# A hybrid attention layer: the stick-breaking projections move from the projection stage to the dilated stage, one mask product in four moves to Pool, and the weights of the last stage load earlier

## What was changed

Four things are changed at once. (1) The projection stage makes only q, k and v of the dilated heads, and stores the normalised, transposed tokens `hT` to DRAM. Its order has more streams, x has four buffers instead of three, the rotary buffers three instead of two, the copy of the turned q and k moves from DVE to ACT, and only three of the six blocks of `w_in` are loaded at the start. (2) The dilated stage loads `hT` again and makes the 96 stick-breaking products (8 matmuls of 512 columns each) between its own; its partial sums are evacuated per unit (256 queries) instead of per group (512), and V has one buffer for each dilation instead of two. (3) The mask product of every fourth unit is made by Pool. (4) In the last quarter of the dilated stage the first keys, queries and feed-forward weights of the last stage are loaded, and the scaled `w_out` is made by Pool.

```diff
 def proj_streams():
...
-        d_out.append((("qtc", b), 0.7, [("qt", b)]))
-        vs.append((("vs", 16 * G + b % 4), 1.8, [("hc", b)]))
-        a_out.append((("vc", b), 0.6, [("vs", 16 * G + b % 4), ("vo", b - 2)]))
+        a_t.append((("qtc", b), 1.02, [("qt", b)]))
+        vs.append((("vs", b), 1.8, [("hc", b)]))
+        a_v.append((("vc", b), 0.6, [("vs", b), ("vo", b - 2)]))
         vo.append((("vo", b), 2.5, [("vc", b)]))
         if b % 4 == 3:
-            for kind, n in SBP:
-                m = 16 * G + 4 + (n if kind == "kq" else 8 + n)
-                vs.append((("vs", m), 1.8, [("hc", b)]))
...
+            ho.append((("ho", G), 5.0, [("hc", b)]))
...
 def pool_proj(e, K):
-    for j in range(6):
-        e.dma_start(out=K.W[j][:], in_=...).then_inc(K.s_w[j], 16)
+    pool_ident(e, K)
+    for j in range(3):
+        weights(j)
     pool_consts(e, K)
...
         if kind == "tab":
+            if 2 <= n < 5:
+                weights(n + 1)
...
+        else:
+            e.wait_ge(K.s_hc, 4 * n + 4)
+            e.dma_start(out=K.h_d[n], in_=K.hT[n % 2][:]).then_inc(K.s_ho[n % 2], 16)
...
 def dil_streams():
...
+        S.append((("S", u), 0.3, [("ex", u - 2)]))
+        ex.append((("ex", u), 0.08 + 0.9 * f, [("S", u), through(u - 4)]))
+        if u % 4 == 3:
+            mp.append((("mp", u), 0.1 + 2.0 * f, [("ex", u)]))
+        else:
+            mk.append((("mk", u), 0.05 + 0.64 * f, [("ex", u)]))
+        first = a["kb"] == 0
+        PV.append((("PV", u), 0.42, [("mp" if u % 4 == 3 else "mk", u), ("vl", 3 * p + k)] + ([freed_by(u - 2)] if first else [])))
+        if not a["last"]:
+            PV.append((("PX", CROSS.index(u)), 0.15, [freed_by(u - 1)]))
...
+    for G in range(8):
+        hl.append((("hl", G), 6.0, [("vs", 12 * (G - 1) - 1)]))
+        for n in range(12):
+            m = 12 * G + n
+            vs.append((("vs", m), 1.8, [("hl", G)]))
+            needs = [("vs", m), ("ko", 8 * G + n - 4) if n < 8 else ("so", G - 2)]
+            if n % 2 == 0:
+                a_out.append((("oa", m // 2), 0.6, needs))
+            else:
+                d_out.append((("od_", m // 2), 0.7, needs))
...
+    early = [("S", 3 * PAIR_UNITS - 1), ("ko", 63), ("so", 7)]
+    pf.append((("pf", 0), 4.0, early))
+    for c in range(8):
+        pf.append((("pf", 1 + c), 6.0, early[:1] + [("ws", c - 2)]))
+        ws.append((("ws", c), 3.1, [("pf", 1 + c)]))
+    ring.append((("rg", 0), 2.0, early[:1]))
+    return {"PE": [PV, S, vs], "ACT": [a_ev, a_rec, a_out, ex], "DVE": [d_ev, d_div, d_out, mk], "POOL": [ring, mp, ws],
+            "SP": [vl, od, hl, ko, so, pf]}
...
 def pool_dil(e, K):
     e.memset(K.ones[:], 1.0).then_inc(K.s_ones, 1)
+    e.wait_ge(K.s_wcol, 16)
+    for kind, n in DIL.turns["POOL"]:
+        if kind == "rg":
+            e.wait_ge(K.s_sc, 3 * PAIR_UNITS)
+            for k in range(3):
+                pool_weights(e, K, k)
+        elif kind == "mp":
+            w = unit_width(n)
+            e.wait_ge(K.s_ex, n + 1)
+            e.tensor_tensor(out=K.P[n % 4][:, :, 0:w], in0=K.P[n % 4][:, :, 0:w],
+                            in1=K.dm[:, 0:w].unsqueeze(1).to_broadcast([128, 2, w]), op=ALU.mult).then_inc(K.s_mp, 1)
+        else:
+            e.wait_ge(K.s_wf[n % 2], 16 * (n // 2 + 1))
+            e.tensor_scalar(out=K.Wo[:, n, :], in0=K.xr[n % 2][:], scalar1=K.wcol[:, n:n + 1], scalar2=None,
+                            op0=ALU.mult).then_inc(K.s_wo, 1)
```

More of the change, by code:

```diff
@@ L121, in __init__, with pool_ident @@
         self.length = max(free.values())
+def pool_ident(e, K):
+    e.memset(K.ident[:], 1.0).then_inc(K.s_fill, 1)
+    e.wait_ge(K.s_fill, 1)
+    e.affine_select(out=K.ident[:], in_=K.ident[:], pattern=[[-1, 128]], base=0, channel_multiplier=1,
+                    compare_op=ALU.is_equal, fill=0.0).then_inc(K.s_fill, 1)
+    e.wait_ge(K.s_fill, 2)
+    e.drain().then_inc(K.s_ident, 1)
 def pool_consts(e, K):
-    n = 0
-    for t in (K.ident, K.tri, K.sl, K.mk, K.dm):
+    n = 2
+    for t in (K.tri, K.sl, K.mk, K.dm):
         e.memset(t[:], 1.0).then_inc(K.s_fill, 1)
@@ L205, in proj_streams @@
[L205 to L215, removed]
+            ho.append((("ho", G), 5.0, [("hc", b)]))
+    return {"PE": [nt, qt, qk, vs], "ACT": [a_norm, a_qk, a_h, a_qsq, a_t, a_v, a_sq],
+            "DVE": [d_norm, d_qk, d_sum, d_rot], "POOL": [rope, rot],
+            "SP": [xl, rl, vo, ho]}
@@ L285, in pe_proj @@
         else:
-            G, k = divmod(n, 16)
-            h = K.hT[G % 2]
             bank_free(step)
-            e.wait_ge(K.s_hc, 4 * G + min(k, 3) + 1)
-            if G == 0 and k in (0, 4, 8, 12):
-                e.wait_ge(K.s_w[{0: 2, 4: 4, 8: 3, 12: 5}[k]], 16)
+            e.wait_ge(K.s_hc, n + 1)
+            if n == 0:
+                e.wait_ge(K.s_w[2], 16)
             for c in range(8):
[L293 to L300, removed]
-            m.then_inc(K.s_vs, 1)
[L304 to L319, removed]
+                m = e.matmul(K.banks[PROJ.bank[step]], lhsT=K.hT[n // 4 % 2][:, c, sl(n % 4, 128)], rhs=K.W[2][:, c, :],
+                             start=(c == 0), stop=(c == 7))
+            m.then_inc(K.s_vs, 1)
 def act_proj(e, K):
@@ L464, in sp_proj @@
         if kind == "xl":
[L465 to L467 removed]
+            if n >= 4:
+                e.wait_ge(K.s_hn, n - 3)
+            e.dma_start(out=K.xs[n % 4][:], in_=K.x_d[sl(n, 128), :]).then_inc(K.s_x[n % 4], 16)
             if n == 0:
@@ L492, in sp_proj @@
-    for k in range(4):
-        e.wait_ge(K.s_ko[k], 16 * 16)
+        else:
+            e.wait_ge(K.s_hc, 4 * n + 4)
+            e.dma_start(out=K.h_d[n], in_=K.hT[n % 2][:]).then_inc(K.s_ho[n % 2], 16)
     for k in range(2):
         e.wait_ge(K.s_vo[k], 16 * 16)
-        e.wait_ge(K.s_so[k], 16 * 4)
-def dil_units():
-    units, groups = [], []
-    for p in range(4):
-        for r in (16, 4, 1):
-            nb = NB // r
-            for c in range(r):
-                for kb in range(0, nb, 2):
-                    g = len(groups) if kb % 4 == 0 and (r < 16 or c % 2 == 0) else len(groups) - 1
-                    if g == len(groups):
-                        groups.append(dict(p=p, r=r, c=c, q0=kb))
-                    units.append(dict(p=p, r=r, c=c, kb=kb, g=g, last=kb + 2 == nb))
-                    groups[g]["end"] = len(units) - 1
-    return units, groups
@@ L520 @@
-UNITS, GROUPS = dil_units()
-CPS = [g for g, a in enumerate(GROUPS) if a["r"] == 16]
-ADS = [g for g, a in enumerate(GROUPS) if a["r"] != 16]
-FINAL = [g for g, a in enumerate(GROUPS) if a["r"] == 1]
+        e.wait_ge(K.s_ho[k], 16 * 4)
+UNITS = [dict(p=p, r=r, c=c, kb=kb, last=kb + 2 == NB // r)
+         for p in range(4) for r in (16, 4, 1) for c in range(r) for kb in range(0, NB // r, 2)]
+CPS = [u for u, a in enumerate(UNITS) if a["r"] == 16]
+ADS = [u for u, a in enumerate(UNITS) if a["r"] != 16]
@@ L526, in unit_width, with freed_by, through, last_of @@
+FINAL = [u for u, a in enumerate(UNITS) if a["r"] == 1 and a["kb"] % 4 == 2]
+CROSS = [u for u, a in enumerate(UNITS) if not a["last"]]
+PAIR_UNITS = len(UNITS) // 4
 def unit_width(u):
     return 384 if UNITS[u]["last"] else 512
+def freed_by(u):
+    if u < 0:
+        return ("cp", -1)
+    return ("cp", CPS.index(u)) if UNITS[u]["r"] == 16 else ("ad", ADS.index(u))
+def through(u):
+    if u < 0 or UNITS[u]["last"]:
+        return ("PV", u)
+    return ("PX", CROSS.index(u))
+def last_of(p, k):
+    return max((u for u, a in enumerate(UNITS) if a["p"] == p and a["r"] == (16, 4, 1)[k]), default=-1)
@@ L530, in dil_streams @@
 def dil_streams():
-    S, PV, ex, mk, a_ev, d_ev, vl, od = ([] for _ in range(8))
+    S, PV, vs, ex, mk, a_ev, d_ev, a_rec, d_div, a_out, d_out = ([] for _ in range(11))
+    mp = []
+    vl, od, hl, ko, so, pf, ring, ws = ([] for _ in range(8))
     for p in range(4):
         for k in range(3):
-            prev = max(u for u, a in enumerate(UNITS) if a["p"] == p - 2 and a["r"] == (16, 4, 1)[k]) if p >= 2 else -1
-            vl.append((("vl", 3 * p + k), 6.0, [("PV", prev)]))
+            vl.append((("vl", 3 * p + k), 6.0, [("PV", last_of(p - 1, k))]))
@@ L538, in dil_streams @@
         k = (16, 4, 1).index(a["r"])
-        S.append((("S", u), 0.35, [("ex", u - 2)]))
-        ex.append((("ex", u), 0.08 + 0.9 * f, [("S", u), ("PV", u - 4)]))
-        mk.append((("mk", u), 0.05 + 0.64 * f, [("ex", u)]))
-        crosses = a["kb"] % 4 == 2 and not a["last"]
-        PV.append((("PV", u), 0.75, [("mk", u), ("vl", 3 * a["p"] + k), freed_by(a["g"] + crosses - 2)]))
-    for g, a in enumerate(GROUPS):
-        end = ("PV", a["end"])
-        p = a["p"]
+        p = a["p"]
+        S.append((("S", u), 0.3, [("ex", u - 2)]))
@@ L558, in dil_streams @@
-    return {"PE": [PV, S], "ACT": [a_ev, ex], "DVE": [d_ev, mk], "SP": [vl, od]}
-def freed_by(g):
-    if g < 0:
-        return ("cp", -1)
-    return ("cp", CPS.index(g)) if GROUPS[g]["r"] == 16 else ("ad", ADS.index(g))
```

(182 more changed lines are left out.)

258 lines of the change are left out of this document (101 added, 157 removed).

## What the kernel has to compute

```python
S, D, HEAD_DIM, D_FF = 4096, 1024, 64, 2816              # batch 8, one layer
DILATED_PAIRS = ((128, 1), (512, 4), (2048, 16))         # (window, dilation)
h = rmsnorm(x, attn_norm_w)
proj = h @ w_in                       # 6 x 512 columns: qa, ka, va, qs, ksb, vs
qa, ka = rope(rmsnorm(qa per head)), rope(rmsnorm(ka per head))
o_dil = sum over DILATED_PAIRS of banded softmax attention (every r-th key),
        merged by their softmax denominators            # 8 heads, uses qa, ka, va
o_sb = stick_breaking(qs, ksb, vs)                       # 8 heads, sigmoid breaks
x = x + concat(rmsnorm(o_dil), rmsnorm(o_sb)) @ w_out
h = rmsnorm(x, ffn_norm_w)
x = x + (silu(h @ w_gate) * (h @ w_up)) @ w_down
```

## The kernel as it stood

| | |
|---|---|
| time, median of 3 runs | 2697.64 us (2696.77 to 2698.85) |
| the profiled execution: its own time / its span | 2697.41 us / 2695.8 us (core 5) |
| spans of the 8 cores | 2669.8 to 2695.8 us |
| busy over the span: PE, DVE, ACT, POOL | 88%, 73%, 71%, 11% |
| PE busy / granted clock, 500 to 600 us | 80.70 of 100 us / 0.67 |
| PE busy / granted clock, 1200 to 1300 us | 99.26 of 100 us / 1.00 |
| Pool's half of a rotary product (L456), 128x512 f32 | 64 of them, mean 2047 ns |

### One profiled run, no edit

The page is one execution under the profiler, slowest core; times in us unless marked ns, Lnnn a source line. Parts: engine busy times, 40 slices in busy tenths (PEclk is TensorE's granted clock), DMA queues, the critical chain, the costliest instruction groups (busy, mean ns, idle before and its releaser), DMA issues.

```text
span 2695.8 us, 46622 instructions; the slowest of 8 cores (2669.8 to 2695.8 us)
## 1 busy us (share of the span) xinstructions
PE 2365.1 (88%) x13168; PEld 985.6 (37%) x13168; DVE 1957.3 (73%) x2870; ACT 1926.9 (71%) x2689; POOL 289.1 (11%) x307
## 2 busy tenths in 40 slices
PE   1899899787872778999989988999999999999999
PEld 0344444444440233333333333333333333333443
DVE  0866754566775877898788888888888888887522
ACT  1444332688773777979978988898899889899352
POOL 2534332000003000000000000000000000000010
PEclk9999999666675788999999999999999999999999
DMA  8222221411005368635732654364356356446473
GB/s 150 81 89 88 79 79 49 134 48 48 17 15 150 108 137 176 126 117 136 135 102 96 130 126 90 103 129 124 98 121 118 100 146 124 102 101 114 128 141 86
DMA packets 140277, 285.75 MB, mean 106 GB/s; under 512 B 32384, under 2 KB 71424, under 8 KB 140032
## 3 DMA queue, kind: packets, MB, share of 16 engines
q0 software_dynamic: 34432, 104.35, 23.8%
q1 hardware_dynamic: 105600, 178.43, 20.7%
HBM read 328.34 MB, written 58.72 MB: 144 GB/s over the span
## 4 chain that ended last, share of the span: by engine, by line
PE 64%; issue 9%; DVE 8%; ACT 8%; DMA 5%; POOL 4%; POOLq 2%; DVEq 0%; SPq 0%; ACTq 0%; another core or an unknown queue 0%
PE pb L962 19%; PE pb L976 11%; PE pb L887 5%; PE pb L916 5%; PE pb L300 4%; PE pb L902 4%; PE pb L900 4%; PE pb L940 3%; POOL t L456 3%; PE pb L622 2%; ACT P L652 2%; PE pb L281 2%; PE pb L606 2%; POOLq L150 2%; PE pb L609 2%
## 5 line engine op out<-in xcount | busy, mean ns | idle before, releaser
L962 PE MATMUL pb<-h2T,ring 128*128 128x512 bf16 x2816 | 678.6, 382 | 12.4 <-DMA ring<-wgu 6.8
L1009 ACT ACTIVATE E<-pb 128x1024 bf16<-128x1024 f32 (+1 forms) x576 | 562.1, 976 | 129.8 <-PE pb L887 89.4
L962 PEld LDWEIGHTS pb<-h2T,ring 128*128 128x128 bf16 x2816 | 252.4, 98 | 355.2 <-issue 96.6
L1124 DVE TENSOR_TENSOR E<-E,X 128x2048 bf16<-128x2048 bf16 x256 | 312.6, 1221 | 57.2 <-ACT X L1020 55.4
L976 PE MATMUL pb<-Wd,actT 128*128 128x512 bf16 x1408 | 337.5, 384 | 6.8 <-DVE actT L1171 6.8
L1020 ACT ACTIVATE X<-pb 128x1024 bf16<-128x1024 f32 (+1 forms) x288 | 281.4, 977 | 85.1 <-PE pb L902 79.3
L1243 POOL DMA_DIRECT2D ring<-wgu x176 | 93.3, 530 | 2025.7 <-PE pb L962 1679.9
L1014 ACT ACTIVATE sp<-sp 128x1024 bf16<-128x1024 bf16 (+1 forms) x288 | 291.0, 1014 | 10.2 <-DVE sp L1114 9.5
L887 PE MATMUL pb<-q,kv 64*128 64x512 bf16 (+1 forms) x1152 | 225.2, 386 | 68.8 <-DMA q<-qs 35.3
L1087 DVE TENSOR_SCALAR E<-E 128x2048 bf16<-128x2048 bf16 (+1 forms) x288 | 191.9, 666 | 68.0 <-ACT E L1009 67.5
L1114 DVE TENSOR_TENSOR sp<-E 128x1024 bf16<-128x1024 bf16 (+1 forms) x288 | 190.2, 660 | 47.1 <-DVE E L1107 34.7
(11 more groups left out here) (94 smaller groups left out, 3230.9 us busy)
## 6 DMA issues: line engine op xcount, KB each, us to landing
ring<-wgu POOLq DMA_DIRECT2D x176, 512.0 KB, 6.1
kv<-kv SPq DMA_DIRECT2D x144, 256.0 KB, 3.2
xs<-x SPq DMA_DIRECT2D x32, 512.0 KB, 3.7
xr<-x SPq DMA_DIRECT2D x32, 512.0 KB, 4.1
x<-xr SPq DMA_DIRECT2D x32, 512.0 KB, 2.9
xy<-x SPq DMA_DIRECT2D x32, 512.0 KB, 3.5
out<-xy SPq DMA_DIRECT2D x32, 512.0 KB, 2.8
V<-vdil SPq DMA_DIRECT2D x8, 1024.0 KB, 6.5
```

The lines of the kernel that those rows point to most:

```text
L962: m = e.matmul(K.banks[MIX.bank[(kind, n)]], lhsT=K.ring[n % 3][:, c, sl(1 if up else 0, 128)], rhs=K.h2T[t % 2][:, c, :], start=(c == 0), ...
L1009: e.activation(out=K.E[i % 4][:, par, :, seen(i)], in_=K.pb[0][:].rearrange("p (h t) -> p h t", h=2)[:, :, seen(i)], func=AF.Exp).then_inc ...
L1124: a = e.tensor_tensor(out=ei[:].rearrange("p r h t -> p r (h t)"), in0=ei[:].rearrange("p r h t -> p r (h t)"), in1=K.X[n % 2][:].rearrang ...
```

## Forecast, written ahead of the run

The prediction took PE to bound the projection stage, with no engine full in the dilated stage. Its terms summed as 2697 - 199 (projections) + 47 (dilated) - 25 (last stage) = 2520 us, range 2455 to 2595 us.

## On the chip

The kernel now needs 4.8% less time.

The changed kernel takes 2567.68 us (2563.05 to 2631.48, 4 runs) against 2697.2 us (2695.04 to 2698.85, 4 runs) of the kernel before: ratio 0.9515, 95% interval 0.9499 to 0.9532, so about 130 us or 4.8% faster. The profiled execution took 2563.05 us; its slowest core, shown here, spans 2561.5 us.

The account below looks back on a forecast made before the run.

Parts of the forecast that it names:

- The projection stage: Start of the kernel: 179 us leave PE, DVE becomes the longest engine, loop 255 us, end near 306 us instead of 505.
- The last stage: Final stage: loads already there and no Pool work beside DVE give back about 25 us.
- the halved loads: Start of the projection stage: half of the weights load later, so the loop starts 5 to 10 us earlier.
- the step that failed: Dilated stage: expected to take 352 us, 47 more than before, with the 179 us of PE work that arrive.
- the term of 157 us: Dilated stage: PE's own work at full clock, from 234 us busy; with 179 us arriving it makes 336.
- The rule, busy time times clock: Dilated stage: PE's 234 us busy times clock 0.67 was taken as its 157 us of work at full clock.
- Two sums in the prediction: Projection stage: about 213 us of PE stay after 179 leave 384; dilated stage: ACT comes to about 280 us.
- if the denser work brings the clock back: Dilated stage: condition for PE's 336 us at full clock, where the clock had been 0.67.
- Pool's mask products: Dilated stage: one unit in four lengthened, perhaps needing 2 to 4 us, partly hidden by the four buffers.
- The way to end slower that I gave: Pool's 4 us products slow DVE: dilated stage 480 us, projections end at 370, total 2737 us; chance of slower 0.03.
- The sum: Whole kernel: 2697 - 199 + 47 - 25 = 2520 us, for the projection, dilated and last stages.

## Looking back

### Why the prediction held in its direction and range, and which step failed

**The main cause.** The kernel is about 130 us faster (ratio 0.9515) because 768 matmuls, about 178 us of PE, left a projection stage that PE held (busy 372 of 418 us) and moved into a dilated stage in which PE was busy for 263 of 335 us at a clock of 0.66. The projection stage became 185.6 us shorter: 168 us in its loop, where PE's busy time fell by 170 us, and 17 us at its start. The dilated stage became only 77.9 us longer, since the moved matmuls took PE's idle time and the clock there rose to 0.94. The last stage became 26.6 us shorter. These three terms are read from the traces; that the moved matmuls cost little in their new place was tried: with seven eighths of them left out, 155 us of PE work, the dilated stage became only 34 us shorter. It was then still 31 us longer than in the kernel before, which is the price of the rest of the change there. The new order and the extra buffers of the projection stage came with the move and were not tried apart.

**The projection stage.** I predicted that PE's load falls, that DVE becomes the longest engine, and that the stage ends near 306 us. It ended at 289.8 us. DVE is busy for 212 and PE for 202 of the 250 us of the loop, for which I had put 255 us. The miss is the start: I gave the halved loads 5 to 10 us, and it came 17 us earlier. The loop began at 39.8 us, when the last q and k weights were there, where it had begun with the first product at 57 us. The cause that I named was wrong as well: with all six weight blocks loaded at the start the kernel took 2564 to 2570 us and the loop started at 40.9 us. The traces show what had held the start: PE's first instruction waited until 54.9 us for a signal of Pool, whose drain stood behind six weight loads and took 42.4 us; ahead of the loads it takes 0.04 us.

**The dilated stage, the step that failed.** I wrote "PE's own work there is 234 x 0.67 = 157 us at full clock; the 179 us that arrive make 336" and a stage of 352 us. PE was busy for 384 us, and the stage, to its last instruction, took 413 us: 61 us more than I gave. Two things are wrong in the term of 157 us for what PE does besides the projections.

- I took the stage's start at 505 us from slices of the page; it started at 475.4 us, so PE was busy for 263 us, not 234. By the same rule that is 174 us.
- The rule, busy time times clock, does not hold. The moved matmuls were under way for 184 of PE's 384 us, so the rest took 200 us, at a clock of 0.94. The values and denominators did speed up (256 columns from a mean of 373 ns to 295 and 286 ns), but the scores of the two larger dilations did not: they read every 16th or 4th column, and a score matmul in a stretch of dilation 16 has a median of 414 ns at clock 1.00 and 407 ns at 0.61. With neighbouring columns read instead it has 267 ns, and the kernel took about 2531 to 2536 us, the stage 27 us less.

To PE's 384 us come 29 us of idle time inside the stage, where I had allowed 16. Most of it is a wait of 10 us at the start, for the tokens that come back from DRAM, which I had put at nothing, and 14 us in the last 43 us, behind the last moved matmul (PE busy for 28.5 us, clock 0.64), where nothing fills the gaps. That the rate was set by PE and not by DVE was tried by cutting DVE's mask products to a quarter: 9 us less DVE work in a stretch of 70 us made it 1 us shorter.

Two sums in the prediction do not come out. Taking 179 from PE's 384 us in the projection stage leaves 205 us, not 213, and ACT's 231 us with 48 evacuations of 0.6 us make 260 us, not 280. By the true boundaries ACT had 260 us before and was busy for 288 us after, so that 280 came near by luck.

**The clock.** The condition "if the denser work brings the clock back" held: the clock is 1.00 in the stretches with projections, and 0.57 and 0.79 in the same stretches with seven eighths of the projections' matmuls left out.

**Pool's mask products.** I gave them 2 to 4 us each, partly hidden; they took 1.7 us for 768 and 2.3 us for 1024 elements, and set nothing that the kernel's time shows: with all mask products on DVE it took 2562 to 2567 us. DVE was not relieved either (busy 58.3 us of a stretch of dilations 4 and 1 against 58.7), because its own products last up to 2.6 us, in place of 0.7, when one of Pool's is under way. The way to end slower that I gave, four units in 10 us and a projection stage of 370 us, did not come: four units took 8.4 us (48 in 101 us), where the kernel before took 6.8 us, and the projection stage ended at 290 us.

**The last stage.** I gave 25 us, and 26.6 us were measured from the last instruction of the dilated stage on. Of these 12.5 us lie ahead of the stage's first product, which comes after 8.1 us instead of 20.6 us, and 14.1 us behind it. It was not tried by itself.

**The sum.** By the true boundaries the projection stage gained 13 us less than I gave (it ended 16 us earlier than forecast, but the end before lay 30 us earlier than I had read), the dilated stage grew by 31 us more, and the last stage gained 2 us more. That is 43 us, the profiled execution's 2563 us against 2520; the median is 5 us higher, inside the range of 2455 to 2595 us. It is so near in part by luck: the dilated stage took 61 us more than the 352 us forecast, and an earlier start, whose cause I had wrong, gave part of that back.

### What to carry to other kernels

Work moved from a stage that its engine holds into one where that engine waits can cost far less than its duration there, here 34 us for 155 us of PE work. What it does cost hangs on what else that stage holds: read the busy time of every engine in the receiving stretches first, and mark the stages at their events, not at slices. Before dividing an engine's busy time by its clock, check at both levels of the clock whether the instruction scales; a strided operand may not. Moving a share of elementwise work to Pool need not relieve DVE: here DVE's remaining products became longer by nearly as much as the others had taken. A signal that sits behind a drain on Pool can wait for loads that have nothing to do with it; put the drain ahead of them.

### What the runs showed of the hardware that was not expected

- Four score matmuls span 0.90 us at a stride of 16 bf16 columns and 0.62 us at a stride of 4, at a clock of 0.50 and at 1.00 alike; at unit stride they span 0.61 us at 0.50 and 0.39 us at 1.00. In the Trainium skill, "SBUF — State Buffer", the box on cachelines in section "Door 1: The DMA port swizzle" says that SBUF is read in lines of 16 bytes and that bf16 may be strided by up to 8 for free. The slow stride of 16 fits it; the stride of 4 does not, as its 0.62 us against 0.39 us show, and here the measurement decides. Both operands were made contiguous at once, so which of them costs the time stays open.
- 48 mask products fewer on DVE left its busy time in a stretch of dilations 4 and 1 within half a microsecond of what it was.
- With the moved matmuls PE held a clock of 1.00 in two neighbouring stretches, busy for 99.5 of 100.5 us. With seven eighths of those matmuls left out, and nothing else changed, the clock there was 0.79 and 0.57, with PE busy for 76.7 of 94 us.
- A drain of Pool behind six weight loads took 42.4 us on the profiled core of the kernel before and 41.1 to 43.0 us on the other seven; ahead of such loads it took 0.04 us.
